# First feed-forward block: high weights against both parts of the values in one product of 512 columns

### What does this kernel compute?

```python
def swiglu_ffn(x, w_gate_up, w_down):
    h = x @ w_gate_up
    gate, up = h[..., :D_FF], h[..., D_FF:]
    return (jax.nn.silu(gate) * up) @ w_down

for i in range(DEPTH):                # DEPTH = 2, D_MODEL = 1024, D_FF = 2816
    h = rmsnorm(x, norm_g[i, 0])
    ...                               # i = 0: RWKV-7 time mix; i = 1: sliding-window attention
    x = x + rmsnorm(h, norm_g[i, 1])
    h = swiglu_ffn(rmsnorm(x, norm_g[i, 2]), ffn_w_gate_up[i], ffn_w_down[i])
    x = x + rmsnorm(h, norm_g[i, 3])
```

### Which lines change?

In the first feed-forward block (L == 0) the products of the gate and up tiles are formed in another way. Before, each of the eight 128-row steps had three products of 256 columns into 256 columns of a bank. Now the high weights meet high and low values side by side in one product of 512 columns, which fills the bank, and the low weights meet the high values in one of 256 columns, added to the bank's first half. VectorE sums the two halves of the bank: for the gate into `y[:, f % 2]`, which ScalarE's Silu now reads, for up into `y[:, 2 + f % 2]`, which the multiplication reads. The down products and the second block are as before.

```diff
--- before.py
+++ after.py
@@ -1209,6 +1209,11 @@
 
                 return mm(o, raw_tile(n)[:, kt * P:kt * P + P], b, first)
 
+            def both_parts(bank, n, kt):
+
+                mm(banks(bank), c_hi_tile(n)[:, kt * P:kt * P + P], xhl[:, kt, :, :].rearrange("p a b -> p (a b)"), kt == 0, False)
+                return mm(banks(bank)[:, 0:NA], c_lo_tile(n)[:, kt * P:kt * P + P], xhl[:, kt, 0, :], False, kt == KT - 1)
+
             def wait_weights(n):
                 if in_two[n]:
                     wait_split(pe, n)
@@ -1294,7 +1299,7 @@
                             for kt in range(KT):
                                 if f == 0 and up == 0:
                                     wait_n(i, kt)
-                                ins = three(banks(bank)[:, 0:NA], n_c, kt, xhl[:, kt, 0, :], xhl[:, kt, 1, :], kt == 0, False)
+                                ins = both_parts(bank, n_c, kt)
                             ins.then_inc(cw_used, 1)
                             n_c += 1
                     if f >= 1:
@@ -1732,10 +1737,15 @@
                         n += 1
                         if L == 1 and f >= 1:
                             turned(f - 1)
-                        act.wait_ge(cw_used, n)
+                        if L == 0:
+                            act.wait_ge(rk_r, NHP + f + 1)
+                            gate = y[:, f % 2, :]
+                        else:
+                            act.wait_ge(cw_used, n)
+                            gate = banks(f % 2)[:, 0:w]
                         if f >= 2:
                             act.wait_ge(up_r, FT * L + f - 1)
-                        act.activation(sg[:, f % 2, 0:w], banks(f % 2 if L else 2 * f % 4)[:, 0:w], ACT.Silu).then_inc(sg_r, 1)
+                        act.activation(sg[:, f % 2, 0:w], gate, ACT.Silu).then_inc(sg_r, 1)
 
                         c_round(n + WBUF)
                         n += 1
@@ -2150,10 +2160,19 @@
                 w = NA if L == 0 else OWN
                 for f in range(FT + 1):
                     if f < FT:
+                        if L == 0:
+                            dve.wait_ge(cw_used, n + 1)
+                            if f >= 2:
+                                dve.wait_ge(sg_r, f - 1)
+                            dve.tensor_reduce(y[:, f % 2, :], banks(2 * f % 4).rearrange("p (h a) -> p a h", h=2), AX_X, ALU.add).then_inc(rk_r, 1)
                         c_lo(n + WBUF)
                         n += 1
                         dve.wait_ge(cw_used, n + 1)
-                        o = banks(f % 2)[:, OWN:NA] if L else banks((2 * f + 1) % 4)
+                        if L == 0:
+                            own.link(dve.tensor_reduce(y[:, 2 + f % 2, :], banks((2 * f + 1) % 4).rearrange("p (h a) -> p a h", h=2), AX_X, ALU.add))
+                            o = y[:, 2 + f % 2, :]
+                        else:
+                            o = banks(f % 2)[:, OWN:NA]
                         dve.wait_ge(sg_r, FT * L + f + 1)
                         dve.tensor_tensor(hid[:, f % 2, 0:w], sg[:, f % 2, 0:w], o[:, 0:w], ALU.mult).then_inc(up_r, 1)
                         c_lo(n + WBUF)
```

### What did one profiled run look like?

The page is one execution under the profiler, slowest core; times in us unless marked ns, Lnnn a source line. Parts: engine busy times, 40 slices in busy tenths (PEclk is TensorE's granted clock), DMA queues, the critical chain, the costliest instruction groups (busy, mean ns, idle before and its releaser), DMA issues.

```text
span 1140.6 us, 33246 instructions; the slowest of 8 cores (1125.1 to 1140.6 us)
## 1 busy us (share of the span) xinstructions
PE 999.3 (88%) x14546; PEld 861.8 (76%) x14546; DVE 647.9 (57%) x999; ACT 548.5 (48%) x1044; POOL 287.8 (25%) x297
## 2 busy tenths in 40 slices
PE   4999999999577888777877779899999989799997
PEld 2847777877466666666666668799999989599997
DVE  3781214032467877787875553865565674656554
ACT  3134335222276777766765460544444443445553
POOL 0000111022345445545453321322232221210000
PEclk8999999999689999999998889999999999899999
DMA  8413443510301102113114033255655633357991
GB/s 261 146 59 114 163 161 134 178 71 38 103 29 52 62 20 78 50 32 77 41 41 138 25 95 109 67 175 187 185 182 182 189 128 114 108 186 251 330 328 70
DMA packets 45039, 141.41 MB, mean 124 GB/s; under 512 B 4768, under 2 KB 6944, under 8 KB 44896
## 3 DMA queue, kind: packets, MB, share of 16 engines
q1 hardware_dynamic: 39360, 119.29, 32.8%
q0 software_dynamic: 5392, 19.89, 4.5%
q10 hardware_dynamic: 144, 0.11, 0.0%
HBM read 121.97 MB, written 17.30 MB: 122 GB/s over the span
## 4 chain that ended last, share of the span: by engine, by line
PE 66%; issue 14%; DVE 7%; POOL 6%; ACT 6%; DMA 1%; DVEq 0%; POOLq 0%; ACTq 0%
PE ps L778 63%; POOL SP L727 3%; PE ps L939 2%; DVE Wc L1976 1%; DMA h<-xT 1%; POOL XT L721 1%; POOL Kc L717 1%; DVE y L2114 1%; DVE xn L2135 1%; ACT XT L1562 1%; ACT XT L1565 1%; POOL T L696 1%; DVE X L1972 1%; DVE T L2024 1%; ACT T L1626 0%
## 5 line engine op out<-in xcount | busy, mean ns | idle before, releaser
L1665 ACT ACTIVATE cwh<-ring 128x1024 fp32r<-128x1024 f32 x108 | 112.3, 1055 | 106.3 <-PE ps L778 106.2
L778 PE MATMUL ps<-xhl,cwh 128*128 128x256 f32 x768 | 143.1, 287 | 2.6 <-POOL xhl L755 1.4
L2073 DVE TENSOR_TENSOR cwl<-ring,cwh 128x1024 fp32r<-128x1024 f32 x86 | 104.5, 1232 | 57.2 <-ACT cwh L1665 54.2
L778 PEld LDWEIGHTS ps<-xhl,cwh 128*128 128x128 f32 x768 | 121.1, 194 | 5.0 <-DVE xhl L2132 2.4
L778 PE MATMUL ps<-xhl,cwl 128*128 128x256 f32 x384 | 109.4, 285 | 0.0
L727 POOL TENSOR_SCALAR SP<-S,pend 128x64 f32<-128x64 f32 x112 | 61.5, 549 | 118.9 <-DVE S L1989 100.9
L1837 DVE TENSOR_TENSOR wl<-wst,wh 128x1024 fp32r<-128x1024 f32 x16 | 21.8, 1359 | 117.8 <-ACT wh L1448 114.9
L762 POOL TENSOR_TENSOR cwl<-ring,cwh 128x1024 fp32r<-128x1024 f32 x22 | 52.9, 2405 | 128.6 <-ACT cwh L1665 128.6
L778 PE MATMUL ps<-xh,wh 128*128 128x512 f32 x256 | 81.9, 401 | 0.0
L778 PE MATMUL ps<-xl,wh 128*128 128x512 f32 x256 | 79.4, 391 | 0.0
L778 PE MATMUL ps<-xh,wl 128*128 128x512 f32 x256 | 79.0, 390 | 0.0
(11 more groups left out here) (265 smaller groups left out, 2353.2 us busy)
## 6 DMA issues: line engine op xcount, KB each, us to landing
ring<-wt SPq DMA_DIRECT2D x134, 512.0 KB, 4.9
wst<-wt SPq DMA_DIRECT2D x26, 512.0 KB, 3.6
craw<-wt SPq DMA_DIRECT2D x26, 512.0 KB, 6.1
kv_scratch<-ost POOLq DMA_DIRECT2D x16, 512.0 KB, 2.9
wa_scratch<-ost POOLq DMA_DIRECT2D x16, 512.0 KB, 2.9
T<-wa_scratch SPq DMA_DIRECT2D x16, 256.0 KB, 4.1
vin<-kv_scratch SPq DMA_DIRECT2D x16, 256.0 KB, 3.1
T_b<-wa_scratch SPq DMA_DIRECT2D x16, 256.0 KB, 3.1
```

Of the source, the lines that this page charges most:

```text
L778: return pe.matmul(o, a, b, start=start, stop=stop, skip_group_check=True)
L1665: act.activation(c_hi_tile(n), loaded_tile(n), ACT.Copy).then_inc(cw_hi, 1)
L2073: dve.tensor_tensor(c_lo_tile(n), loaded_tile(n), c_hi_tile(n).bitcast(F32), ALU.subtract).then_inc(cw_lo, 1)
```

### How long did it take before?

| what | value |
|---|---|
| time, median of 3 runs | 1137.92 us (1137.41 to 1141.14) |
| profiled execution | 1142.38 us, span of its slowest core 1140.6 us |
| spans of the eight cores | 1125.1 to 1140.6 us |
| TensorE busy | 999.3 us, 88% of the span |
| VectorE, ScalarE, GpSimd busy | 647.9, 548.5, 287.8 us |
| first feed-forward block in the trace | 731 to 927 us |

### What was predicted before the run?

The prediction took TensorE to bound the first feed-forward block. Joining 352 pairs at 13.5 ns each saves 4.7 us, counted as 4.5 us, with at most 0.5 us lost at the last hidden tile: 1133.5 us, range 1131.0 to 1136.8.

### Faster or slower?

The kernel needs nearly the same time, 0.32% less.

| | before | changed |
|---|---|---|
| median | 1139.51 us | 1136.76 us |
| ratio, 95% interval | | 0.9968 [0.9955, 0.9982] |
| profiled execution, slowest core | 1140.6 us | 1134.4 us |

The changed kernel is 0.32% faster, between 0.18% and 0.45%; on 1139.5 us that is 3.6 us, between 2.0 and 5.1. The 1136.76 us lie only 0.04 us inside the forecast range (1131.0 to 1136.8) and 3.3 us above the forecast of 1133.5. Half of this comes from the kernel before: the median of its 22 executions is 1.6 us above the one that the forecast started from. The other half is a smaller gain, 2.8 us between the medians where 4.4 were forecast. The medians are of all executions, the ratio leaves out those in which the cores of a die showed a lower clock and took longer (one of the kernel before, six of the changed one), so the ratio is the fair measure.

The account below looks back on a forecast made before the run.

Parts of the forecast that it names:

- over 0.3%: Whole kernel: the case that the change makes it faster by over 0.3%, chance 0.67; within 0.3% had 0.27.
- a product has a fixed price besides its columns: TensorE, first feed-forward block: two products of 256 columns cost 240 ns, one of 512 costs 226, so about 14 ns fixed.
- each joined pair saves 13.5 ns: Gate and up products on TensorE: 352 joined pairs at 13.5 ns save 4.7 us, counted as 4.5 us.
- the sums on VectorE are hidden: Two sums per hidden tile, about 0.65 us each, fit a period of 8.6 us holding about 5.3 us of VectorE work.
- the last hidden tile loses at most 0.5 us: End of the block: a weight tile's split sits between hidden and its remainder anyway, so at most 0.5 us is lost.
- The way to a slower kernel: Alternating widths gain nothing, later hidden product meets GpSimd's split, each hidden tile waits 0.2 us: 1142 us; slower had 0.06.

### Why the forecast held, and which term was mis-sized

**The main cause of the outcome.** The change made the kernel 0.32% faster (0.18% to 0.45%), because in the first feed-forward block TensorE has 352 products fewer over the same columns, and a product has a price besides its columns. TensorE is busy there for 100 us of 100 at the full clock, so every ns of it counts. One hidden tile (its gate and up products and a tile of down products) fell from 8.640 to 8.527 us on all eight cores, 0.113 us, 22 times, 2.5 us in all. With the same products split again and VectorE's sums kept, a hidden tile took 8.640 us and the kernel as long as before (ratio 1.0002, 0.9978 to 1.0027). The 2.5 us (0.22%) lie within the interval of the ratio; the 1.1 us between them and its middle no part of the trace accounts for, and the interval does not ask for one.

**How far the number was luck.** The forecast was 1133.5 us from 1137.9, 0.39% faster; 1136.76 came, 0.04 us inside the range. Half of the 3.3 us between them is the kernel before, which turned out 1.6 us slower than its first three executions said. The measured 0.32% looks closer to the forecast than the work behind it: the block itself gave 2.5 us, 0.22%, where 4.5 us were counted. Whether the gain is over 0.3%, as the forecast thought likely, the interval leaves open.

**That a product has a fixed price besides its columns: right, at the full clock.** The forecast read 120 ns for 256 columns in this block and 226 for 512 in a stage in which all products are wide, so 14 ns fixed; to the nanosecond it is 226.7, and 13.3 fixed. When all gate and up products were made 512 wide, they settled at 226 to 227 ns here too, with new weights each time and in one bank. The Trainium skill ("TensorE: Matmul & The Clock Gate", section "Back-to-back issue gap") has a fixed part beside the columns too, 2.5 ns at the full clock for a product by itself; in these streams of fp32r products, each with a weight load of its own, it is 13.3 (120 less the 106.7 that 256 more columns cost), and here the measurement decides. At the half clock it is gone: there 256 columns took 213 to 214 ns and 512 took 426 to 427, and the join saved nothing. That touches only about 3.4 us near the start of the block, in which some of the cores ran at that clock.

**That each joined pair saves 13.5 ns: too much, it saved 7.** This is the step that missed: the forecast took the distance of wide products from a stage in which all are wide, and that of narrow ones from one in which all are narrow, and so counted 347 ns for the two; alternating, a wide and a narrow one took 353. Over 352 pairs the term came to 2.5 us, not the 4.5 to 4.7 forecast. The loss is one of changing width. With all eight wide products of a tile ahead of its eight narrow ones a pair took 349 ns, and in that run the first five wide ones behind narrow ones stood 228 to 236 ns apart and the rest 227. One passage from narrow to wide cost 20 ns there, and 20 ns again when all gate and up products were wide and only the down products narrow; with 16 passages in a hidden tile, as in the changed kernel, they cost 0.100 us together, 6 ns each. What in the engine takes this time the runs do not show.

**That the sums on VectorE are hidden: right.** They took 0.69 us each (the forecast had 0.65, from a copy of as many elements that took 0.68), and raised VectorE from 62 to 77 us of work in 100. With the sums left out and the products joined a hidden tile took 8.527 us all the same, and TensorE waited for VectorE 0.3 us in the whole block, as before the change and after it. The gate's sum fell into time in which VectorE had waited for ScalarE's copy of the weights.

**That the last hidden tile loses at most 0.5 us: it lost nothing.** Between the hidden product and its split VectorE makes the low part of a weight tile, and it has to wait for ScalarE's high part of it anyway: 1.01 us before the change, 0.28 after it, when the hidden product came later. TensorE's wait stayed at 0.3 us.

**The way to a slower kernel did not come, in either half.** The forecast had named two dangers: that wide and narrow products in alternation gain nothing, and that the later hidden product collides with GpSimd's split of the down tile. The alternation did cost, but only half of the gain; and the later hidden product did not run into GpSimd's split of the down tile, though closely: it ended at 836.90 us and GpSimd began at 836.95 in the changed kernel. The forecast had not worked this distance out, so that it sufficed was luck.

```profile
836.48 0.42 DVE L2177 TENSOR_TENSOR hid<-sg,y 128x256 f32<-128x256 f32 x1
836.95 2.41 POOL L762 TENSOR_TENSOR cwl<-ring,cwh 128x1024 fp32r<-128x1024 f32 x1 [6.12 <-ACT cwh L1670]
837.39 2.25 DVE L2182 TENSOR_TENSOR hhl<-hid,hhl 128x256 fp32r<-128x256 f32 x1 [0.49 <-ACT hhl L1756]
```

The split of hidden behind it (the third row) did run into it: 2.25 us, to 0.28 us after GpSimd's end, where the same instruction takes 0.42 at the last hidden tile, with GpSimd idle. It was so before the change (2.42 us), and TensorE starts on the result only at 844.1 us, 4.4 us after it is there. By the Trainium skill ("SBUF — State Buffer", section "Who interferes with whom") a VectorE instruction with two inputs in SBUF contends with a GpSimd instruction that reads SBUF; the trace agrees, 2.25 us beside GpSimd and 0.42 without.

### What carries over to other kernels?

Where TensorE is full at the full clock and the same weights meet two operands that lie side by side, one product of 512 columns instead of two of 256 saves a fixed price per product, here 7 ns in alternation with narrow products and 11 with eight of a width in a row, and a sum of two halves on an engine with idle time can be free. Read the price of a product from the distance of starts in a stretch of the same mix of widths: prices of pure stretches, added up, gave nearly twice the gain that came. Before putting an addition on another engine, look where in the period it falls, and what starts right behind it there: here 0.05 us lay between the hidden product and a GpSimd instruction of 2.4 us.

### What did the runs show of the hardware that was not expected?

After narrow products of 256 columns some five wide ones of 512 stand 228 to 236 ns apart before they settle at 227, 20 ns for the passage; in strict alternation the price of a pair (353 ns) stays 6 ns above the sum of the settled prices (227 and 120), in a pattern that repeats every three pairs (232, 118, 241, 120, 236, 113 ns). Narrow products alone, in the kernel before, stand 120 ns apart, whether the weight tile is new or the one before.

The fixed price of a product is one of the full clock. In the few us of the block at a granted clock of 0.50 (core 2 of the kernel before, core 1 of the changed one) three narrow products took 0.64 us, and a wide and a narrow one took 0.64 us as well:

```profile
738.00 0.63 PE L778 MATMUL ps<-xhl,cwh 128*128 128x256 f32 x2
738.43 0.41 PE L778 MATMUL ps<-xhl,cwl 128*128 128x256 f32 x1
738.64 0.63 PE L778 MATMUL ps<-xhl,cwh 128*128 128x256 f32 x2
...
729.85 0.63 PE L778 MATMUL ps<-xhl,cwh 128*128 128x512 f32 x1
730.27 0.41 PE L778 MATMUL ps<-xhl,cwl 128*128 128x256 f32 x1
730.49 0.63 PE L778 MATMUL ps<-xhl,cwh 128*128 128x512 f32 x1
```
